# A 24-slot weight ring with whole-matrix loads in an encoder trunk with grouped experts

### What does this kernel compute?

```python
for layer in range(DEPTH):                       # DEPTH = 2
    if layer % 2 == 0:
        mix = concat([gla_mixer(...), diff_mixer(...)]) @ w_out_mix
    else:
        mix = pool_mixer(x, w_pool, pool_scale)  # (window mean - x) @ w_pool * scale
    x = layer_norm(ALPHA * x + mix, ln_g[layer, 0], ln_b[layer, 0])
    # router: best group of 4 experts, the best 2 inside it, gates normalised
    for e in range(16):                          # w_*[e]: 1024 x 1024 float32, 4 MiB each
        h = silu(xt @ w_gate[e]) * (xt @ w_up[e])
        y = y + gates[:, e:e+1] * (h @ w_down[e])
    x = layer_norm(ALPHA * x + y, ln_g[layer, 1], ln_b[layer, 1])
```

### Which lines change?

The ring has 24 slots; `ln_par`, the gate tables, the mixer constants and part of the arena now live in slots that are handed over later. Behind the first units each load is a whole matrix of four units, with eight consecutive rows of it in each partition instead of four; single units are used for units 24 to 31 of layer 0 and for the last matrix of layer 1. With that layout the moving operand of gate, up and gather is read four columns of every eight. The scatter of expert n-1 is issued behind the first unit of gate n; only the last expert's stands behind its own down matrix. Norm rows of the two middle norms are loaded as one row each, spread over the partitions by TensorE and copied by ScalarE; the pool scale likewise, and its product with `w_pool` is now ahead of the pooling matmuls. 37 matmuls of 128 x 128 per layer write results that nobody reads (`keep_busy`).

```diff
-RING, UNIT = 20, 2048
-PAIR = 2
+RING, UNIT = 24, 2048
+MATRIX_UNITS = 4
...
+def pieces_of(layer):
+    for matrix in range(TURN_UNITS // MATRIX_UNITS):
+        units = MATRIX_UNITS
+        if layer == 0 and matrix < RING // MATRIX_UNITS:
+            units = 2
+        elif layer == 0 and matrix < RING // MATRIX_UNITS + 2 or layer == 1 and matrix == TURN_UNITS // MATRIX_UNITS - 1:
+            units = 1
+        for first in range(0, MATRIX_UNITS, units):
+            yield MATRIX_UNITS * matrix + first, units
...
+                elif slot == SLOT_TABLES:
+                    sp.wait_ge(oT_psum, 4)
+                elif slot == SLOT_NORM0:
+                    sp.wait_ge(x_ready, NT)
...
+            def after_layer_0(slot, units):
+                if slot < MATRIX_UNITS:
+                    sp.wait_ge(x_ready, 3 * NT)
...
-            def stream(dst, lhs, layer, unit0, turns0, layer_turn):
+            def stream(dst, lhs, layer, unit0, turns0, layer_turn, between=None, columns=True):
...
                             last = mm(dst[SLOTS * h:SLOTS * (h + 1), :], lhs[:, k % 4, SLOTS * (k // 4):SLOTS * (k // 4 + 1)],
-                                      ring[:, slot, D * kk + HALF * h:D * kk + HALF * (h + 1)],
+                                      fours(weight, h) if columns else weight[:, HALF * h:HALF * (h + 1)],
                                       start=k == 0, stop=k == KD - 1)
                     last.then_inc(unit_used, 1)
+                    if between and q == 0:
+                        between()
...
-                stream(bank[4], xgT, layer, unit0, turns0, layer_turn)
+                stream(bank[4], xgT, layer, unit0, turns0, layer_turn, (lambda: scatter(n - 1)) if j else None)
...
+            def keep_busy(dst, count):
+                for _ in range(count):
+                    mm(dst[:, 0:P], ident, ident, start=True, stop=True)
...
+            for i in (1, 2):
+                pe.wait_ge(landed[NORM_SLOT[i]], between_landed(NORM_SLOT[i], turns0))
+                for n in range(2):
+                    for h in range(2):
+                        done = 4 * (i - 1) + 2 * n + h
+                        if done >= 2:
+                            pe.wait_ge(row_copied, done - 1)
+                        mm(bank[4 + h][:, :], ones[0:1, :], norm_par[i][0:1, n, HALF * h:HALF * (h + 1)],
+                           start=True, stop=True).then_inc(row_psum, 1)
...
             pe.wait_ge(x_ready, 2 * NT)
-            pe.wait_ge(landed[POOL_SLOT[0]], pool_landed(0, turns0))
+            pe.wait_ge(pool_scaled, 1)
...
-                dve.wait_ge(ln_in[i], 32)
+                dve.wait_ge(*((norm0_in, 32), (row_copied, 4), (row_copied, 8), (norm3_in, 32))[i])
```

More of the change, by code:

```diff
@@ L52 @@
 NONE = 1000.0
-RING, UNIT = 20, 2048
-PAIR = 2
+RING, UNIT = 24, 2048
 W_IN_UNITS, W_OUT_UNITS = 12, 4
 MIX_UNITS = W_IN_UNITS + W_OUT_UNITS
-EXPERT_UNITS = 12
+MATRIX_UNITS = 4
+EXPERT_UNITS = 3 * MATRIX_UNITS
 TURN_UNITS = NE * EXPERT_UNITS
[L64 to L71, removed]
+MIX_SLOT = (4, 5, 6, 7, 12, 13, 18, 20) + (4, 5, 6, 7) + (12, 13, 18, 20)
+SLOT_SCALED, SLOT_EARLY, SLOT_QK, SLOT_GLA, SLOT_BIAS, SLOT_UNUSED, SLOT_PROB, SLOT_SOFT = 0, 2, 8, 9, 10, 11, 14, 15
+HIGH_SLOT, LOW_SLOT = (22, 16, 17), 21
+SLOT_TABLES, SLOT_NORM0 = 19, 23
+POOL_UNITS = 2
+SLOT_WINDOWS, SLOT_W_POOL, SLOT_NORM1, SLOT_NORM2 = 0, 1, 2, 3
+BETWEEN_LOADS = (2, 1, 2, 2)
+SLOT_NORM3 = 4
+NORM_SLOT = (SLOT_NORM0, SLOT_NORM1, SLOT_NORM2, SLOT_NORM3)
+FIRST_SLOT = (0, MATRIX_UNITS)
 C_GQ, C_GK, C_GV, C_GG, C_LR = 0, 256, 512, 1024, 1536
@@ L87, in mix_landed, with loads_of_slot, between_landed @@
     return 16 * MIX_SLOT[:u + 1].count(MIX_SLOT[u])
[L90 to L103, removed]
+def pieces_of(layer):
[7 more added lines that the diff above has]
+            yield MATRIX_UNITS * matrix + first, units
+PIECES = [dict(pieces_of(layer)) for layer in range(2)]
+def loads_of_slot(layer, slot, upto=TURN_UNITS):
+    return sum(moe_slot(layer, j) == slot for j in PIECES[layer] if j < upto)
+def between_landed(slot, turns0):
+    return turns0 * (16 * loads_of_slot(0, slot)) + 16 * (MIX_SLOT.count(slot) + BETWEEN_LOADS[slot])
 def moe_landed(layer, j, turns0, layer_turn):
[L108 to L111, removed]
     slot = moe_slot(layer, j)
-    value = layer_turn * (16 * turn_loads(layer, slot)) + 16 * (MIX_SLOT.count(slot) + j // RING + 1)
+    value = layer_turn * (16 * loads_of_slot(layer, slot)) + 16 * (MIX_SLOT.count(slot) + loads_of_slot(layer, slot, j + 1))
     if layer:
-        value = turns0 * (16 * turn_loads(0, slot)) + (value + 16 * POOL_SLOT.count(slot))
+        value = turns0 * (16 * loads_of_slot(0, slot)) + (value + 16 * sum(BETWEEN_LOADS[slot:slot + 1]))
     return value
@@ L149, in reached @@
     return max(P * s - POOL_REACH, 0), min(P * (s + 1) + POOL_REACH, TOKENS)
-C_IDENT, C_ALPHA, C_RANK, C_ONES, C_IOTA, C_EARLIER, C_FOLD, C_WIDTH = 0, 128, 256, 384, 512, 640, 656, 672
-M_CUM, M_REST, M_FLIP, M_WIDTH = 0, 512, 768, 896
+C_IDENT, C_RANK, C_ONES, C_IOTA, C_EARLIER, C_FOLD, C_WIDTH = 0, 128, 256, 384, 512, 528, 544
+M_CUM, M_REST, M_FLIP, M_ALPHA, M_WIDTH = 0, 512, 768, 896, 1024
 def constants():
@@ L162, in constants @@
     c[:, C_IDENT:C_IDENT + P] = np.eye(P)
-    c[:, C_ALPHA:C_ALPHA + P] = np.eye(P) * np.float32(ALPHA)
+    mix[:, M_ALPHA:M_ALPHA + P] = np.eye(P) * np.float32(ALPHA)
     inside = s % CHUNK
@@ L248, in build @@
             xT_r = mixer_only.enter_context(nc.sbuf_tensor("xT_r", [P, KD, TOKENS], F32R))
-            w_lr_r = [mixer_only.enter_context(nc.sbuf_tensor(f"w_lr{i}_r", [P, KD, 2 * GATE_RANK], F32R)) for i in range(2)]
         ring = sb("ring", [P, RING, UNIT])
         xT = sb("xT", [P, KD, TOKENS])
-        w_lr_parts = sb("w_lr_parts", [P, 2, KD, 2 * GATE_RANK])
         consts = sb("consts_sb", [P, C_WIDTH])
         ident = consts[:, C_IDENT:C_IDENT + P]
-        alpha_ident = consts[:, C_ALPHA:C_ALPHA + P]
         rank_tri = consts[:, C_RANK:C_RANK + P]
@@ L261, in build @@
         earlier = consts[:, C_EARLIER:C_EARLIER + 16]
-        mix_consts = sb("mix_consts_sb", [P, M_WIDTH + 2 * P])
+        w_lr_r = [slot_r[SLOT_TABLES][:, 256 * i:256 * (i + 1)].rearrange("p (k n) -> p k n", k=KD) for i in range(2)]
+        w_lr = ring[:, SLOT_TABLES, 256:512].rearrange("p (k n) -> p k n", k=KD)
+        mix_consts = ring[:, SLOT_TABLES, 512:512 + M_WIDTH + 2 * P]
         gla_norm_w, diff_norm_w = mix_consts[:, M_WIDTH:M_WIDTH + P], mix_consts[:, M_WIDTH + P:M_WIDTH + 2 * P]
-        pool_scale_sb = mix_consts[:, 0:D]
+        alpha_ident = mix_consts[:, M_ALPHA:M_ALPHA + P]
+        gla_keep = ring[:, SLOT_TABLES, 1792:2048].bitcast(I32).rearrange("p (d n) -> p d n", d=2)
         x_sb = sb("x_sb", [P, NT, D])
-        ln_par = sb("ln_par", [P, 2, 2, D])
+        norm_par = [ring[:, slot, :].rearrange("p (b n) -> p b n", b=2) for slot in NORM_SLOT]
         small = sb("small", [P, SMALL])
-        gla_keep = sb("gla_keep_sb", [P, 2, P], I32)
         more_rounds = sb("more_rounds_sb", [1, DEPTH], I32)
@@ L315, in build @@
         rel_bias_sb = ring[:, SLOT_BIAS, 0:1536].rearrange("p (h n) -> p h n", h=DIFF_HEADS)
-        gla_tmp = ln_par[:, :, :, :].rearrange("p a b n -> p (a b n)")
+        gla_tmp = ring[:, SLOT_SCALED:SLOT_SCALED + 2, :].rearrange("p s n -> p (s n)")
         q_mid = gla_tmp[:, 0:1024].rearrange("p (i n) -> p i n", i=4)
@@ L322, in build @@
         k_rest = gla_tmp[:, 3072:4096].rearrange("p (t n) -> p t n", t=NT)
-        arena = sb("arena", [P, 2496])
+        arena = sb("arena", [P, 1664])
         prob = arena[:, 0:512].rearrange("p (b n) -> p b n", b=2)
@@ L329, in build @@
         bias_row = arena[0:4, 1024:1536]
[L330 to L333, removed]
+        gate_lrT = ring[0:2 * GATE_RANK + 1, SLOT_BIAS, 1536:1792]
+        gate_w = early[0:2 * GATE_RANK + 1, 3584:4096]
+        rel_in = ring[0:BUCKETS, SLOT_BIAS, 1792:1796]
+        sq_junk = arena[:, 1536:1664]
         lam_in = arena[:, 0:256]
-        w_lr = w_lr_parts[:, 1]
@@ L344, in build @@
-        xT_flat = xT[:, :, :].rearrange("p k n -> p (k n)")
[L345 to L349, removed]
+        pick = arena[:, 1024:1152].rearrange("p (t n) -> p t n", t=NT)
+        rank_r = arena[:, 1152:1312].rearrange("p (t r e) -> p t r e", t=NT, r=ROUNDS + 1)
@@ new lines, in build @@
+        parts = arena[:, 0:256].rearrange("p (t n) -> p t n", t=NT)
+        xT_flat = xT[:, :, :].rearrange("p k n -> p (k n)")
+        silu_g = hidden = xT_flat[:, 0:512]
+        hT = xT_flat[:, 512:1024].rearrange("p (j n) -> p j n", j=4)
+        y_sb = xT_flat[:, 1024:1536]
+        scatT = xT_flat[:, 1536:1792].rearrange("p (t n) -> p t n", t=NT)
+        scat = xT_flat[:, 1792:2048].rearrange("p (t n) -> p t n", t=NT)
+        pool_m = ring[:, SLOT_WINDOWS, 0:NT * 4 * (P + POOL_REACH)].rearrange("p (s g t) -> p s g t", s=NT, g=4)
@@ L350, in build @@
```

(133 more changed lines are left out.)

15 lines of the change are left out of this document (3 added, 12 removed).

### Where does the old version spend its time?

How to read it: one execution, slowest core, us unless ns; L and a number is a source line. 1 busy time by engine, 2 the same in 40 slices (tenths; PEclk the granted TensorE clock), 3 DMA queues, 4 the chain that set the end, 5 groups by cost and what they waited for, 6 DMA issues and landing times.

```text
span 1118.0 us, 12362 instructions
## 1 busy us (share of the span) xinstructions
PE 1025.6 (92%) x5102; PEld 447.9 (40%) x5102; DVE 259.1 (23%) x566; ACT 149.3 (13%) x271; POOL 10.3 (1%) x24
## 2 busy tenths in 40 slices
PE   6999868999999999999999569999999999999995
PEld 5998653333333333333333433333333333333331
DVE  4666752111111111111111641111111111111114
ACT  6535520000000000000001121000000000000001
POOL 1000000000000000000000000000000000000000
PEclk9999887999999999999999859999999999999998
DMA  9735693999999999999999989999999999999993
GB/s 360 290 114 226 237 410 151 430 428 428 426 427 429 427 427 429 426 428 427 427 428 417 427 340 375 429 428 426 427 427 428 428 428 426 429 428 426 428 429 142
DMA packets 35049, 432.18 MB, mean 387 GB/s; under 512 B 3911, under 2 KB 5207, under 8 KB 8236
## 3 DMA queue, kind: packets, MB, share of 16 engines
q1 hardware_dynamic: 33276, 425.39, 90.4%
q0 software_dynamic: 1712, 5.92, 1.3%
HBM read 430.24 MB, written 1.06 MB: 386 GB/s over the span
## 4 chain that ended last, share of the span: by engine, by line
PE 82%; DMA 8%; DVE 7%; issue 1%; ACT 1%; DVEq 0%; SPq 0%
PE bank L862 55%; DMA ring<-w_up_dram 8%; PE bank L565 5%; PE bank L841 5%; PE bank L894 5%; PE bank L583 3%; PE bank L584 2%; PE bank L585 2%; DVE xT L1521 2%; DVE small L1401 1%; DVE x_sb L1407 1%; DVE x_sb L1415 1%; PE bank L952 1%; DMA ring<-x_T_dram 0%; PE bank L723 0%
## 5 line engine op out<-in xcount | busy, mean ns | idle before, releaser
L862 PE MATMUL bank<-ring,arena 128*64 128x512 f32 x2048 | 453.7, 600 | 5.7 <-DMA ring<-w_up_dram 3.7
L862 PEld LDWEIGHTS bank<-ring,arena 128*64 128x64 f32 x2048 | 145.5, 138 | 309.2 <-issue 303.0
L862 PE MATMUL bank<-ring,xT 128*64 128x512 f32 x1024 | 226.8, 595 | 0.0
L1515 DVE TENSOR_TENSOR xT<-xT,bank 128x512 f32<-128x512 f32 x32 | 22.0, 689 | 490.3 <-PE bank L862 490.3
L862 PEld LDWEIGHTS bank<-ring,xT 128*64 128x64 f32 x1024 | 70.6, 137 | 133.3 <-issue 128.6
L894 PE MATMUL bank<-xT,arena 64*128 64x512 f32 x256 | 63.6, 615 | 28.7 <-DVE xT L1521 28.7
L1164 ACT ACTIVATE xT<-bank 128x512 f32<-128x512 f32 x32 | 19.1, 597 | 494.0 <-PE bank L862 494.0
L981 ACT ACTIVATE arena<-bank 128x512 f32<-128x512 f32 (+3 forms) x71 | 34.0, 479 | 317.6 <-PE bank L841 274.8
L1521 DVE COPY xT<-bank 128x512 f32<-128x512 f32 x32 | 22.1, 692 | 213.0 <-PE bank L862 213.0
L841 PE MATMUL bank<-x_sb,arena 128*64 128x512 f32 x272 | 67.7, 620 | 0.0
L894 PEld LDWEIGHTS bank<-xT,arena 64*128 64x128 f32 x256 | 22.1, 186 | 72.0 <-DVE xT L1521 56.9
(11 more groups left out here) (191 smaller groups left out, 599.9 us busy)
## 6 DMA issues: line engine op xcount, KB each, us to landing
ring<-w_gate_dram SPq DMA_DIRECT2D x64, 2048.0 KB, 26.4
ring<-w_up_dram SPq DMA_DIRECT2D x64, 2048.0 KB, 25.8
ring<-w_down_dram SPq DMA_DIRECT2D x63, 2048.0 KB, 24.3
ring<-w_in_units_dram SPq DMA_DIRECT2D x12, 1024.0 KB, 13.9
ring<-w_out_units_dram SPq DMA_DIRECT2D x4, 1024.0 KB, 4.7
ln_par<-ln_g_dram POOLq DMA_DIRECT2D x4, 512.0 KB, 7.7
ln_par<-ln_b_dram POOLq DMA_DIRECT2D x4, 512.0 KB, 8.7
ring<-w_down_dram SPq DMA_DIRECT2D x2, 1024.0 KB, 41.2
```

The lines of the kernel that those rows point to most:

```text
L862: last = mm(dst[SLOTS * h:SLOTS * (h + 1), :], lhs[:, k % 4, SLOTS * (k // 4):SLOTS * (k // 4 + 1)], ring[:, slot, D * kk + HALF * h:D * k ...
L1515: v.tensor_tensor(hidden, silu_g, bank[5][:, :], ALU.mult).then_inc(h_ready, 1)
```

### What were the times without the change?

| | us |
|---|---|
| time, median of 3 runs | 1119.06 |
| profiled execution, its own time / its span | 1119.85 / 1118.0 |
| TensorE busy / VectorE / ScalarE | 1025.6 / 259.1 / 149.3 |
| first and last weight matmul of the experts (L862) | 178.4 and 1102.9 |
| first expert matmul of layer 1 | 666.17 |
| TensorE waits for weight loads, up / (arena, xT) copies of VectorE before a unit | 9.6 / 1.9, 3.9 |
| one L862 record, median | 0.592 |

### What was predicted before the run?

Loads were to bound the kernel: 1119 less 20 us DMA time less up to 8 for traffic, tail and row loads is 1091 us, above TensorE's 1082 (1119 less 28.7, 8 and 5, plus 5). Range 1079 to 1105.

### What happened to the run time?

New time over old: 1.0028, so close to no change.

The changed kernel takes 1120.23 us (median of 20 runs, 1119.21 to 1124.28), the kernel before 1118.2 us in the same comparison; the ratio is 1.0028, 95% interval 1.0018 to 1.0038. The forecast was 1091 us. The gain is missing altogether, and the kernel is a quarter of a per cent slower.

A forecast was written before the change was run, and what follows sets the result against it.

The forecast's parts named there:

- The scatter moved behind the first unit of the next gate: Expert loops: no wait for VectorE's copy, about 0.9 us per expert, 28.7 us in all; alone it would only uncover loads.
- The stretch between the two layers' expert loops: Between the layers: 3 us more for row matmuls and copies ahead of the norm, 2 us for pool scaling before pooling.
- The loads' idle time: Full-ring DMA pauses before each layer: four more slots load 9.8 us further in each place; some 20 us back expected.
- TensorE's waits for loads: End of each layer's expert loop: about 11 us of load waits in both layers together, about 8 of them gone.
- Less to load: DMA loads: less broadcast traffic, shorter tail and row loads save up to 8 us.
- The unread products: TensorE at granted clock 0.50: unread products give back perhaps 2 to 3 us per layer, 5 in the sum.
- Reading the weights four columns of every eight: Gate and up: strongest way to a slower kernel, 15% on 14 us per expert, 67 us, about 1155 us; slower given 0.06.
- The sum: Whole kernel: TensorE's terms give 1082 us, the loads' terms 1091; the later sets the end, 1091 us.

### Why was the prediction wrong?

- **The scatter moved behind the first unit of the next gate: right in size, without worth by itself.** TensorE's expert period fell from 27.17 to 26.20 us, as forecast from the 0.9 us that each scatter waited for VectorE's copy. With this part alone in the kernel before, the time did not move (0.9991, 0.9976 to 1.0006): the waits for the copy fell by 26.9 us, and those for loads rose from 3.7 to 27.0. The forecast had said that this alone would only uncover the loads, and that was so.
- **The stretch between the two layers' expert loops: the step that failed.** The forecast put 3 us for the products that spread the norm rows over the partitions and their copies, and 2 us for the pool scaling ahead of the pooling. The stretch grew by 22.0 us, from 47.6 to 69.6: the norm starts 15.2 us behind the last scatter instead of right with it, and from the norm's start to the pooling it is 8.7 us longer. This is the main cause of the outcome: with the norm rows loaded straight into all partitions and nothing else undone, the stretch was 50.5 us and the kernel took 1102.7 us instead of 1120.2, 1.4% under the kernel before. Three things had been sized wrongly. First, before, the norm waited only for VectorE and the scatter; now VectorE stands behind TensorE, which issues nothing for 7.2 us after the loop. Second, the row products and their copies were put at 3 us in all; the idle TensorE has a granted clock of 0.50 there, a record takes 1.06 us, each product is two records, and products and copies take turns in two banks: 8 us to the fourth copy. Third, the second norm's rows and the pool scale do not run beside the norm but after it, another 9 us with the product of scale and `w_pool`; ScalarE's copies of the second rows stand behind its part in the norm. The pool scaling alone, put at 2 us, cost 5.2 us with the rows loaded by DMA.
- **The loads' idle time: too much expected before layer 0, the wrong way before layer 1.** This is the term of 20 us in the sum that gave 1091. Forecast: some 20 us back of about 25, 9.8 from the four slots in each place. Before layer 0 it fell from 17.3 to 11.4 us, by 5.9, with 4.2 MB more in the ring. Before layer 1 it rose from 8.5 to 27.0 us: four slots wait for the second norm and the rest for layer 1's first products, both late by the longer stretch. How much of the idle time is due to the four slots' hand-over behind the norm alone was not tried. Any ring fills if TensorE comes late enough. With the norm rows loaded into all partitions by DMA it was 4.8 us, with loads in pairs as well none.
- **TensorE's waits for loads: the wrong way.** The forecast took 8 of about 11 us off. Counted as there, over all weight products with their weight loads, they went from 10.8 to 19.0 us. An expert's twelve units, 12.58 MB, take 29.2 us at 431 GB/s, and TensorE now wants them every 26.2 us, so it uses up the ring's head start sooner. By itself this term does not set the end, as the loads do.
- **Less to load: about right, and the larger loads came on top.** Up to 8 us was forecast for less broadcast traffic and tails; the traces show 2.6 MB less, and, not forecast, 431 instead of 428 GB/s, about 6 us each. These are what paid for the longer idle time, which is why the end is only 1 or 2 us later. Whole matrices have their price too: with loads of two units instead of four the changed kernel took 1113.9 us. Its first refill between the layers waits for half as much, and the engines idle some 20 us there instead of 27. Once the norm rows came by DMA, pairs gave no further difference beyond the intervals (1101.0 against 1102.7).
- **The unread products: right, and undersized.** Forecast 4 to 6 us in all for the products whose results nobody reads; without them the changed kernel took 1127.5 us, 7.3 us more. So they are worth keeping. None of them stands at the start of the stretch between the expert loops, and there the granted clock is 0.50 from 610 to 640 us.
- **Reading the weights four columns of every eight: rightly dismissed.** This was the strongest way seen to a slower kernel, at some 67 us. The median record of the expert products is 0.592 us before and after.
- **The sum.** The loads set the end, as forecast, and their sum was 1119 less 20 us of idle time less 8 us of traffic, 1091. In the changed kernel the idle time rose by 12.6 us instead. Even with the norm rows by DMA, loads in pairs, and the loads never pausing between the layers, the kernel took 1101 us: 16 of the 20 us of idle time came back, and of the 8 us about 1, since that kernel moves 431.68 MB at 428 GB/s, only 0.5 MB less than the kernel before.

### What carries over to other kernels?

When both an engine and its loads are near their limit, look at the place where the loads must stop: its length and the moment of the first freed slot set the end, and work taken off the busy engine turned for the most part into waits for loads here (23 of 27 us). Putting small work on an engine that is idle "anyway" puts the others behind it: ask when that engine really arrives after its loop, and at what clock it will run. Here 2.1 MB less traffic, 5 us, were bought with a stretch 19 us longer.

### What did the runs show of the hardware that was not expected?

- TensorE issues nothing for 7.2 us after the last scatter of the expert loop. With the norm rows by DMA it is 7.1 us, although the product that stands there waits for no load; without the unread products 7.3, with loads in pairs 6.8, and with pairs and rows by DMA 6.4. VectorE passes the same end of the loop in at most 2.0 us, the scatter included (605.8 to 607.8 us with the norm rows by DMA). The loop's remaining passes or the supply of instructions beside saturated DMA engines could be the reason. The traces have a load in the instruction queue (one packet of 0.02 MB) that starts 1.6 to 2.3 us behind the last scatter in these five runs, at 608.2 us in the changed kernel, and the next one about 1 to 2 us after TensorE is back. The kernel before has the same pair, 1.8 and 7.8 us behind its scatter. This would fit the supply of instructions, but the queue has such packets elsewhere too, the traces do not tell which engine they are for, and no run here changes them: the cause is open.
- Products with one row of contraction take about as long as full ones: 1.06 us a record of 512 columns at a granted clock of 0.50, where the longest expert record of the kernel before, in the windows at 0.50, has 1.12 us. The line is from the timeline of the changed kernel.

```profile
613.13 10.60 PE L979 MATMUL bank<-ring,consts_sb 1*128 1x512 f32 x12 [7.22 <-issue]
```

- Doubling the size of the loads, with 22,533 packets instead of 35,049, raised the rate by 0.7% only.
